# A hybrid decoder layer on one core: counts in the mask, packed sample rows, and tiles evicted ahead of the low part

## What was changed

Three things change. The mask gets the logarithm of the count added to it (times the square root of the head size), in a new step ahead of the heads, so that the exponential already holds the count; ScalarE's exponential writes the sums, and VectorE's two passes that multiplied and summed go. The rows of the 8 sample tokens are packed as 16 or 8 feature tiles by 8 tokens and turned with one transpose, at the start (x), in the mixer (vg, qa, va, ka, once each in place of once for each half) and at the end (y). And in a block's last slot VectorE evicts tiles 0 to 2 ahead of the low part of a later slot, and tile 3 behind it.

```diff
+            def log_counts():
+                dve.wait_ge(attc_in, 32)
+                for least, gain in ((2.0, math.log(2.0)), (3.0, math.log(1.5))):
+                    link(dve.tensor_scalar(pt[:, :], mult[:, :], least, gain * HD ** 0.5, ALU.is_ge, ALU.mult))
+                    link(dve.tensor_tensor(mask[:, :], mask[:, :], pt[:, :], ALU.add))
+                dve.sem_inc(masks_new, 1)
...
-                act.activation(one, one, ACT.Exp, scale=HD ** -0.5, bias=tiny[:, t0 + 2:t0 + 3])
-                act.activation(two, two, ACT.Exp, scale=HD ** -0.5, bias=tiny[:, t0 + 3:t0 + 4]).then_inc(e_new, 1)
+                act.activation(one, one, ACT.Exp, scale=HD ** -0.5, bias=tiny[:, t0 + 2:t0 + 3],
+                               accum_out=tiny[:, t0 + 4:t0 + 5])
+                act.activation(two, two, ACT.Exp, scale=HD ** -0.5, bias=tiny[:, t0 + 3:t0 + 4],
+                               accum_out=tiny[:, t0 + 5:t0 + 6]).then_inc(e_new, 1)
...
                 dve.wait_ge(e_new, h + 1)
-                dve.tensor_tensor_reduce(one, one, mult[:, 0:P], 1.0, 0.0, ALU.mult, ALU.add,
-                                         tiny[:, t0 + 4:t0 + 5])
-                link(dve.tensor_tensor_reduce(two, two, mult[:, P:3 * P], 1.0, 0.0, ALU.mult, ALU.add,
-                                              tiny[:, t0 + 5:t0 + 6]))
                 link(dve.reciprocal(tiny[:, t0 + 6:t0 + 8], tiny[:, t0 + 4:t0 + 6]))
...
             for n, (kind, m, j, last) in enumerate(CHUNKS):
+                by_tiles = last and kind in ("in", "gla")
+                if by_tiles:
+                    take_tiles(kind, m, MIX + n, range(CN_T - 1))
                 low_at(MIX + n + 3)
-                if last and kind != "lr":
+                if by_tiles:
+                    take_tiles(kind, m, MIX + n, (CN_T - 1,))
...
+                if half == 2:
+                    i = S_ROWS.index((name, grp))
+                    pe.wait_ge(staged, i + 1)
+                    pe.transpose(out[0:AT_T * TS, 0:P], rows_s[:, i % 2, P:P + AT_T * TS], ident[:, :]).then_inc(done, 1)
+                    return
...
+            def stage(name):
...
+                act.wait_ge(proj_new, TILES_BEFORE["in", m] + CN_T)
+                dst = rows_s[:, i % 2, P:P + AT_T * TS].rearrange("p (f b) -> p f b", b=TS)
+                act.activation(dst, proj[name][:, :, TP:T], ACT.Copy).then_inc(staged, 1)
...
-                    mm = pe.transpose(g[:, n, TP:T], xns[0:TS, f], ident[0:TS, 0:TS])
                 mm.then_inc(x_turned, 1)
+                if q == 0:
+                    pe.wait_ge(xs_in, 16)
+                    pe.transpose(g1[:, 2, 0:P], xns[:, :], ident[:, :]).then_inc(xs_turned, 1)
...
+            dve.wait_ge(xs_turned, 1)
+            dve.tensor_copy(x[:, :, TP:T], g1[:, 2, 0:P].rearrange("p (k b) -> p k b", b=TS)).then_inc(xs_new, 1)
...
+                if q == FO_BLOCKS - 1:
+                    pe.wait_ge(xst_new, FO_BLOCKS)
+                    mm = pe.transpose(g[:, 2, 0:P], xst[:, :, :].rearrange("p k b -> p (k b)"), ident[:, :])
...
+            dve.wait_ge(ssq_new, 16)
+            dve.tensor_tensor(sst[:, :, :], ssq[:, 0:1, TP:T].to_broadcast([P, KT, TS]),
+                              ssq[:, 1:2, TP:T].to_broadcast([P, KT, TS]), ALU.add).then_inc(sst_new, 1)
             dve.wait_ge(froot, 1)
-            for half in range(3):
-                n = P if half < 2 else TS
-                dve.reciprocal(tiny[0:n, 4 + half:5 + half], tiny[0:n, half:half + 1]).then_inc(frstd, 1)
...
+            dve.reciprocal(tiny[:, 4:7], tiny[:, 0:3]).then_inc(frstd, 1)
...
-            dve.tensor_scalar(yns[0:TS, 0:done], yns[0:TS, 0:done], tiny[0:TS, 6:7], None, ALU.mult).then_inc(y_new, 1)
...
```

More of the change, by code:

```diff
@@ L16 @@
+import math
 from contextlib import ExitStack
@@ L130, in mixer_plan @@
     for g in range(2):
-        for part in range(3):
+        for part in range(2 + g):
             put(by_buf["vg", 4 * g] + 2 + part, "nat", ("vg", part, g))
@@ L162, in mixer_plan @@
     rec_end = s + 2 + 2 * (TS - 1)
+    put(by_buf["va", 0] - 2, "log_counts", 0)
     for grp in range(2):
@@ L169, in mixer_plan @@
         put(s + 3, "nat", ("ka", 1, grp))
-        put(s + 4, "nat", ("va", 2, grp))
-        put(s + 5, "nat", ("ka", 2, grp))
-        put(by_buf["qa", 4 * grp] + 2, "nat", ("qa", 2, grp))
+        if grp:
+            put(s + 4, "nat", ("va", 2, grp))
+            put(s + 5, "nat", ("ka", 2, grp))
+            put(by_buf["qa", 4] + 2, "nat", ("qa", 2, grp))
         for i in range(H_ATT // 2):
@@ L215 @@
 PLAN = mixer_plan()
+STAGED = {n - 1: arg[0] for n, steps in PLAN.items() for step, arg in steps if step == "nat" and arg[1] == 2}
 S_ROWS = [arg[::2] for steps in PLAN.values() for step, arg in steps if step == "nat" and arg[1] == 2]
@@ L295, in layer_step @@
         xn = at("xn", u_at, [2, D])
-        xns = at("xns", u_at + 2 * D * 4, [D])
+        xns = at("xns", u_at + 2 * D * 4, [P])
         gain_rows = at("gain_rows", u_at + 3 * D * 4, [P])
@@ L341, in layer_step @@
         yn = at("yn", KT * T * 4, [2, D])
-        yns = at("yns", KT * T * 4 + 2 * D * 4, [D])
+        yns = at("yns", KT * T * 4 + 2 * D * 4, [P])
+        xst = at("xst", KT * T * 4 + 2 * D * 4 + P * 4, [KT, TS])
+        sst = at("sst", KT * T * 4 + 2 * D * 4 + 2 * P * 4, [KT, TS])
         g0 = ctx.enter_context(nc.psum_tensor("g0", [P, 4, 512], F32))
@@ L366, in layer_step @@
         x_in, xs_in = sems("x_in", KT // 4), sem("xs_in")
-        x_turned = sem("x_turned")
+        x_turned, xs_turned, xs_new = sem("x_turned"), sem("xs_turned"), sem("xs_new")
         x_even, x_odd = sem("x_even"), sem("x_odd")
@@ L382, in layer_step @@
         vec, act_own = sem("vec"), sem("act_own")
-        misc = sem("misc")
+        misc, staged = sem("misc"), sem("staged")
         gate_l, a_exp = sem("gate_l"), sem("a_exp")
@@ L402, in layer_step @@
         masked, e_new, p_new = sem("masked"), sem("e_new"), sem("p_new")
+        masks_new = sem("masks_new")
         ath_new, atl_new = sem("ath_new"), sem("atl_new")
@@ L409, in layer_step @@
         y_new, y_out = sem("y_new"), sem("y_out")
+        xst_new, sst_new = sem("xst_new"), sem("sst_new")
         def taken(eng, step, arg, n=0):
@@ L464, in _ @@
             load_x(0)
-            sp.dma_start(xns[0:TS, :], x_sample[:, 0, :]).then_inc(xs_in, 16)
+            sp.dma_start(xns[:, :], x_sample[:, 0, :].rearrange("b (k c) -> k b c", c=P)).then_inc(xs_in, 16)
             load_x(1)
@@ L491, in load_v_row @@
                 if b < 2:
-                    sp.wait_ge(rowss_out[b], 16)
-                    sp.wait_ge(rowss_out[1 - b], 16)
+                    sp.wait_ge(rowss_out[0], 16)
                 else:
@@ L556, in _ @@
                 sp.dma_start(y_p[0, half * P:(half + 1) * P, :], yn[:, half, :]).then_inc(y_out, 16)
-            sp.wait_ge(y_new, 3)
             sp.wait_ge(fin_rows, FO_BLOCKS + 2)
-            sp.dma_start(y_s[:, 0, :], yns[0:TS, :]).then_inc(y_out, 16)
+            sp.dma_start(y_s[:, 0, :].rearrange("b (k c) -> k b c", c=P), yns[:, :]).then_inc(y_out, 16)
             sp.wait_ge(y_out, 48)
@@ L639, in _ @@
                     pe.wait_ge(gains_new, 1)
+                    pe.wait_ge(xs_new, 1)
                 pe.wait_ge(x_in[q], 16)
-                if q == 0:
-                    pe.wait_ge(xs_in, 16)
                 for n in range(4):
@@ L646, in _ @@
                     for half in range(2):
-                        pe.transpose(g[:, n, half * P:(half + 1) * P], xn[:, half, f], ident[:, :])
-                    mm = pe.transpose(g[:, n, TP:T], xns[0:TS, f], ident[0:TS, 0:TS])
+                        mm = pe.transpose(g[:, n, half * P:(half + 1) * P], xn[:, half, f], ident[:, :])
                 mm.then_inc(x_turned, 1)
+                if q == 0:
+                    pe.wait_ge(xs_in, 16)
+                    pe.transpose(g1[:, 2, 0:P], xns[:, :], ident[:, :]).then_inc(xs_turned, 1)
             ffn_in(0, FI1)
@@ L675, in nat @@
                 pe.wait_ge(proj_new, TILES_BEFORE["in", m] + CN_T)
-                cols, n = (slice(half * P, (half + 1) * P), P) if half < 2 else (slice(TP, T), TS)
+                if half == 2:
[3 more added lines that the diff above has]
+                    return
                 for t in range(4):
-                    mm = pe.transpose(out[0:n, t * P:(t + 1) * P], proj[name][:, 4 * grp + t, cols],
+                    mm = pe.transpose(out[:, t * P:(t + 1) * P], proj[name][:, 4 * grp + t, half * P:(half + 1) * P],
                                       ident[:, :])
@@ L951, in turn_out @@
                 g = groups[q % 2]
-                for half in range(3):
-                    rows_n, cols = (P, slice(half * P, (half + 1) * P)) if half < 2 else (TS, slice(TP, T))
+                for half in range(2):
                     for n in range(4):
-                        mm = pe.transpose(g[0:rows_n, half, n * P:(n + 1) * P], x[:, 4 * q + n, cols],
```

(100 more changed lines are left out.)

## The program it belongs to

```python
xp = xp + 0.5 * swiglu(rmsnorm(xp, g_ffn1), w_ffn1_in, w_ffn1_out)      # 2048 -> 2 x 5632 -> 2048
qa, ka, va, qg, kg, vg, rg, la = project(rmsnorm(xp, g_mix), w_in, ...)
o_att = dilated_mix_prompt(qa, ka, va)    # 16 heads x 64; patterns (128,1), (512,4), (2048,16)
o_gla, s_fin = gla_chunked(qg, kg, vg, la, 0)                           # 4 heads, 128 x 256
xp = xp + merge(o_att, o_gla, rg, g_att_out, g_gla_out, w_out)
xp = xp + 0.5 * swiglu(rmsnorm(xp, g_ffn2), w_ffn2_in, w_ffn2_out)
# the same for the sample tokens, with cached keys, values and a recurrent state
# in each head, over the keys that any pattern admits, with the count c of patterns:
#   probs = c * exp(s - m) / sum(c * exp(s - m))
return rmsnorm(xp, g_final), rmsnorm(xs, g_final), new_k, new_v, new_state, ...
```

## Baseline

| | |
|---|---|
| time, median of 3 runs | 2129.31 us (2127.81 to 2131.55) |
| the profiled execution: its own time, its span | 2126.48 us, 2124.1 us |
| TensorE busy | 2072.7 us (98%), 16663 matmuls |
| VectorE busy | 1178.6 us (55%) |
| ScalarE busy | 881.6 us (42%) |
| chain that ended last, by engine | PE 88%, DVE 6%, ACT 2%, DMA 2%, issue 1% |
| mean granted TensorE clock | 0.99 |

### One profiled run, no edit

One profiled execution on the slowest core, in us unless ns is written; L12 is line 12 of the kernel. 1 busy time (PEld: TensorE's weight loads), 2 busy tenths in 40 slices (PEclk: granted clock), 3 DMA queues, 4 the chain that ended last, 5 costly groups with the idle time before them and its releaser, 6 DMA issues.

```text
span 2124.1 us, 40426 instructions
## 1 busy us (share of the span) xinstructions
PE 2072.7 (98%) x16663; PEld 2042.5 (96%) x16663; DVE 1178.6 (55%) x1288; ACT 881.6 (42%) x986; POOL 150.1 (7%) x93
## 2 busy tenths in 40 slices
PE   8999999999999999999999899999999999999997
PEld 7999999999999999999987799999999999999997
DVE  6555555555444445655588977655555555544443
ACT  5433434433344335433245635444443334434332
POOL 0000000000000001005342450000000000000000
PEclk9999999999999999999999899999999999999999
DMA  6655565565555565448876464656666655655553
GB/s 193 189 179 181 165 195 178 179 180 182 180 179 179 166 193 150 143 130 298 287 245 196 136 215 153 195 165 195 179 179 181 181 179 168 188 181 178 178 172 109
DMA packets 199865, 387.52 MB, mean 182 GB/s; under 512 B 14475, under 2 KB 22869, under 8 KB 199493
## 3 DMA queue, kind: packets, MB, share of 16 engines
q1 hardware_dynamic: 193312, 377.80, 57.8%
q10 hardware_dynamic: 5796, 6.53, 0.9%
q0 software_dynamic: 656, 1.74, 0.2%
HBM read 376.91 MB, written 9.11 MB: 182 GB/s over the span
## 4 chain that ended last, share of the span: by engine, by line
PE 88%; DVE 6%; ACT 2%; DMA 2%; issue 1%; POOL 0%; ACTq 0%; SPq 0%; DVEq 0%
PE g L575 28%; PE g L576 28%; PE g L577 28%; DVE wl L1379 2%; ACT wh L992 1%; DMA raw<-in_w_out_dram 1%; PE g L772 0%; DVE dif L1566 0%; DMA out_dram<-stream 0%; PE g L839 0%; DVE am L1589 0%; DMA bcast<-rows_q 0%; PE g L955 0%; PE g L678 0%; DVE sm L1639 0%
## 5 line engine op out<-in xcount | busy, mean ns | idle before, releaser
L1379 DVE TENSOR_TENSOR wl<-raw,wh 128x1024 fp32r<-128x1024 f32 x658 | 819.8, 1256 | 793.2 <-ACT wh L992 793.0
L992 ACT ACTIVATE wh<-raw 128x1024 fp32r<-128x1024 f32 x658 | 689.6, 1055 | 872.9 <-PE g L577 837.4
L575 PE MATMUL g<-xh,wh 128*128 128x264 f32 x3584 | 1030.5, 288 | 15.3 <-DVE va L1533 6.7
L576 PE MATMUL g<-xl,wh 128*128 128x264 f32 x3584 | 1023.3, 286 | 0.0
L577 PE MATMUL g<-xh,wl 128*128 128x264 f32 x3584 | 1022.8, 285 | 0.0
L575 PEld LDWEIGHTS g<-xh,wh 128*128 128x128 f32 x3584 | 680.4, 190 | 21.2 <-DVE wl L1379 16.6
L576 PEld LDWEIGHTS g<-xl,wh 128*128 128x128 f32 x3584 | 679.3, 190 | 0.3
L577 PEld LDWEIGHTS g<-xh,wl 128*128 128x128 f32 x3584 | 677.7, 189 | 0.0
L575 PE MATMUL g<-uh,wh 128*128 128x264 f32 x1408 | 400.9, 285 | 0.0
L576 PE MATMUL g<-ul,wh 128*128 128x264 f32 x1408 | 400.6, 284 | 0.0
L577 PE MATMUL g<-uh,wl 128*128 128x264 f32 x1408 | 400.5, 284 | 0.0
(11 more groups left out here) (235 smaller groups left out, 1160.3 us busy)
## 6 DMA issues: line engine op xcount, KB each, us to landing
raw<-in_w_ffn_in_dram SPq DMA_DIRECT2D x352, 512.0 KB, 4.5
raw<-in_w_ffn_out_dram SPq DMA_DIRECT2D x176, 512.0 KB, 3.7
raw<-in_w_in_dram SPq DMA_DIRECT2D x96, 512.0 KB, 4.0
raw<-in_w_out_dram SPq DMA_DIRECT2D x32, 512.0 KB, 5.0
stream<-in_state_gla_dram SPq DMA_DIRECT2D x8, 512.0 KB, 5.4
bcast<-rows_v SPq DMA_DIRECT2D x8, 512.0 KB, 6.6
out_dram<-stream ACTq DMA_DIRECT2D x8, 512.0 KB, 7.4
stream<-in_cache_att_k_dram SPq DMA_DIRECT2D x8, 512.0 KB, 5.9
```

What stands on the lines that cost most here:

```text
L575: pe.matmul(out(n), hi, a, start=first and k == 0, stop=False)
L576: pe.matmul(out(n), hi, b, start=False, stop=False)
L992: act.activation(dst, src, ACT.Copy).then_inc(hi_done, 1)
L1379: dve.tensor_tensor(dst, src, h.bitcast(F32), ALU.subtract).then_inc(lo_done, 1)
```

## Measured

The edit saved 0.98% of the run time.

The changed kernel takes 2107.75 us (median of 4 runs, 2105.25 to 2110.91) against 2129.55 us for the kernel before (4 runs, the three of the table and one more, 2127.81 to 2131.55). The ratio is 0.9902, 95% interval 0.9886 to 0.9917: about 21 us less. The profiled execution took 2106.10 us, with a span of 2104.3 us.

What follows compares the result with a forecast made beforehand. The prediction took TensorE to bound the kernel, with gaps mostly in the mixer. Mask 6, early tiles 4, mixer transposes 4, start and end 1, tail even: about 15 us less, so 2115 us, 2106 to 2125 in 8 cases of 10.

Steps and rivals of the forecast that it cites:

- What bounds the kernel: TensorE bounds it, with most gaps in the mixer; among the attention heads it ends up waiting for VectorE.
- The mask: Among the heads, VectorE loses 15 us of multiply-and-sum passes and gains about 2 us; half counted, about 6 us less.
- half of it is on the path: Of the 13 us of VectorE work saved by the mask, half was counted on the path, about 6 us.
- The early tiles: At block ends, evicting tiles 0 to 2 first shortens TensorE's waits by up to one low part each; 4 us.
- The packed rows: 28 of 32 mixer transposes go, about 4 us of TensorE; start and end transposes give 1 us more together.
- The share of the start: 15 of 16 small transposes at the start go, but their 4.3 us overlap a load; 1 us together with the end.
- The end: Twelve or so small transposes at the end go; 1 us together with the start.
- The tail: One chain more on VectorE ahead of the final mean and less behind it; called even.
- The rival: Among the heads, 32 readouts of ScalarE's sums delay the high parts; time near 2136 us; slower was given 0.06.
- the sum itself: The terms of the whole kernel were added up to about 15 us less.

## Afterwards

### Why the prediction was right, and which of its terms were mis-sized

The main cause of the measured gain, about half of it, is the mask: with ScalarE delivering the sums, VectorE loses two passes for each of 16 heads in the stretch where TensorE waits for its results. With the mask alone the kernel took 0.9973 of the time before (5.7 us of 2128.5); with everything but the mask 0.9954, against 0.9902 for the whole change, so that the mask is worth some 11 of the 21 us (6 to 16 by the intervals) once the other parts are in place; the early tiles and the packed rows together give the other 10. The forecast was 2115 us in a range of 2106 to 2125 us; 2107.75 us was measured, near its lower end.

What bounds the kernel was named rightly: TensorE with gaps in the mixer, and VectorE behind most of them. Of the 19.4 us that the last low part of the weights came earlier, 5 arose in the projections, 8 among the heads, and 3 at the start. That VectorE has to be late for it is not borne out: with GpSimd's products of the sample tokens with their cached keys and values cut to a sixteenth, VectorE was busy 73% of the heads' stretch in place of 87%, and the change still gained 8.6 us there, against 8.4.

The mask was put at 6 us: half of 13 us of VectorE's work, on the ground that only half lies on TensorE's path. Alone it is 5.7 us (2.9 to 8.7), as forecast; no row stood behind the half, so this is in part luck. In company it is 11: the step "half of it is on the path" was mis-sized there. Within this term VectorE's time seemed to come back, since the scalings behind the removed passes (each head's exponentials times one over their sum) grew from 13.6 to 27.0 us by standing behind GpSimd's products. This was not where the gain was decided: with those products cut, which took the stalls away, the change was worth 19 us, about as much as with them.

The early tiles were put at 4 us; alone they gave 3.4 (ratio 0.9984, 0.9973 to 0.9996). The mechanism is in the trace, TensorE's waits on evictions falling from 24.4 to 6.8 us in the whole change. But waits on the scaled probabilities rose by 7 us in the same trace, and by 10 us with the early tiles alone. A wait for VectorE that was taken away was, in these two traces, partly waited for at its next result.

The packed rows were put at 5 us and gave 3.0 alone (ratio 0.9986, 0.9974 to 0.9998; 1.1 by the medians). The share of the start in it was mis-sized: I let its 16 small transposes overlap a load. Before, once it had begun, TensorE waited for the prompt's load for only 0.5 us. Two transposes of the prompt and a small one took 0.82 us (6.90 to 7.72), while two alone take 0.43 us after the change (eight from 5.62 to 7.35), so the small ones held TensorE's queue for some 6 us. Without them TensorE came to the weights 2.8 us earlier (20.62 to 17.78; 0.7 of it because it no longer waits for the sample rows before it begins) and the first low part 3.1 us earlier. The load did cover a part: TensorE now waits for the prompt for 3.6 and 0.7 us ahead of its last two quarters. The end gave 1.3 us over the last output blocks. The tail was called even: the last low part to the end of the span is 27.2 us before and 26.8 after, and in the other traces 28.0 with the old tail and 26.6 to 26.8 with the new one, so it gave up to 1.2 us.

The rival, that readouts of ScalarE's sums hold up the high parts, did not come about. The readouts do cost 190 ns each, 6.0 us for 32. But with the mask alone ScalarE's busy time rose by only 2.9 us, from 881.6 to 884.5, and with the packed rows alone it fell to 877.4, as their copies shrank; in the whole change it is 879.6. VectorE's idle time ahead of the low parts, which ends with ScalarE's high part, fell from 793 to 762 us in the whole change.

The step that failed is the sum itself: the parts were added up as if each had its own price, 15 us. Alone the three gave 3.4, 5.7 and 3.0 us, 12 together; in one kernel they gave 21. They meet in the heads' stretch: up to the first head's slot the three traces add up (8.0 us against 8.5), but from there to the last head's slot the mask alone gained 7.2 us, the early tiles alone lost 4.2 and the packed rows alone lost 9.4 (one trace each, the last from that kernel's slowest run), where the whole change gained 8.4. What carries the extra is not shown by itself. The traces point at the granted clock of TensorE: in the stretch just ahead of the heads and in the first and the second part of the heads it was 0.95, 0.96 and 0.88 before (over 71, 116 and 71 us), and 1.00, 1.00 and 0.91 after (over 65, 109 and 72 us). Worked out from these, 0.05 x 71 + 0.04 x 116 + 0.12 x 71 = 17 us of full-rate time are missing before and 0.09 x 72 = 6.5 us after: an estimate, and an upper bound, since a slow clock costs nothing while TensorE waits. With GpSimd's products cut it is clearer: from the first head's slot to the last one's, TensorE's gaps shrank by 1.8 us (4.4 to 2.6) and the stretch by 8.6, while the clock rose from 0.97 to 1.00 (0.03 of 157 us, some 5 us, an estimate). The mean over the whole span barely shows it (0.990 before, 0.991 after). One place before shows how it falls: TensorE stood waiting for VectorE, and the clock went to 0.50, the lower of its two levels (1.2 and 2.4 GHz), and was at 0.60 when work was there again (each row: the stretch, its length, busy us and instructions of PE, PEld, DVE, ACT and POOL, granted clock, DMA share, GB/s):

```profile
1199.00:1205.00 6.00, 6.00 (x48) 5.52 (x48) 5.21 (x4) 4.29 (x7) 4.23 (x2) 1.00 0.41 136
1205.00:1211.00 6.00, 2.12 (x11) 1.21 (x10) 5.90 (x15) 3.85 (x7) 4.43 (x3) 0.76 0.91 283
1211.00:1217.00 6.00, 1.26 (x6) 1.29 (x7) 5.62 (x8) 2.89 (x5) 2.02 (x1) 0.50 0.00 1
1217.00:1223.00 6.00, 6.00 (x35) 6.00 (x34) 3.37 (x6) 4.67 (x9) 0.00 (x0) 0.60 0.00 0
```

In the third row TensorE is busy 1.26 of 6 us and VectorE 5.62; in the fourth it is busy throughout and issues 35 matmuls where 47 or 48 are usual. If this is what carries the extra, a gap is paid twice, and closing it gives more than its length. A run that holds the clock up without closing the gaps was not made, so this stays the likeliest reading, not a shown cause. The Trainium skill, "TensorE: Matmul & The Clock Gate", Part 1, says that the clock has just two levels and is set by how busy the engine has been of late; these rows agree, the clock standing at 0.50 where TensorE had mostly waited.

### What to carry to other kernels

Price a part that relieves a late engine by taking it out of the finished change as well as by putting it in alone: here the same part was worth 5.7 us alone and 11 us in company. In the trace, look for the results that the bounding engine waits for, not only for a busy share: this change gave 8.4 us among the heads where VectorE had been busy 87% of the stretch, and 8.6 us where it had been busy 73%. A wait that is taken out can move to the next result of the engine that was waited for (24.4 us fell to 10.5 with the early tiles alone, and another wait rose by 10). Small operations between others in the queue of the bounding engine can cost more than their own time (16 of 0.2 us held it for some 6 us), and a load covers them only if the trace shows a wait for it (here half a microsecond before, 4.4 us once they were gone).

### What was unexpected of the hardware

GpSimd's products of 128x1024 (2.2 to 2.7 us each on average) hold up VectorE's instructions for up to their whole length: a scaling of 0.29 us took up to 2.23 us, one of 0.35 us up to 2.47 us. The masked copy of the scores, which reads one operand from PSUM (where TensorE writes) and one from SBUF, was not touched: 278 to 292 ns in all 16 cases. Cutting the products to 64 columns took VectorE's busy time between the first and the last head from 148.5 to 114.8 us and gave 24 us in the kernel before, though the cut also hands the products on sooner, which no run separates. The Trainium skill, "SBUF — State Buffer", "Who interferes with whom", says that the two engines share a port pair which the first to issue keeps for the whole instruction, against VectorE's two-port modes and its instructions with two SBUF inputs; the timeline at 1070 us agrees.

A sum delivered by ScalarE's activation is an instruction of its own, 190 ns for one column of 128 partitions. And the time of the kernel before spread from 2124.28 to 2136.78 us over 29 runs, mostly more than the single parts are worth; with 11 runs of a part of 3 us its interval only just leaves out no change (0.9974 to 0.9998).
